# Two-layer hybrid trunk on eight cores: the shift of the second layer's norm moves from GpSimd to VectorE, and the transposes follow two blocks behind

**Trace summary.** The page is one execution under the profiler, slowest core; times in us unless marked ns, Lnnn a source line. Parts: engine busy times, 40 slices in busy tenths (PEclk is TensorE's granted clock), DMA queues, the critical chain, the costliest instruction groups (busy, mean ns, idle before and its releaser), DMA issues.

```text
span 1474.6 us, 34923 instructions; the slowest of 8 cores (1467.8 to 1474.6 us)
## 1 busy us (share of the span) xinstructions
PE 1274.2 (86%) x13032; PEld 791.4 (54%) x13116; DVE 875.6 (59%) x1534; ACT 697.4 (47%) x1350; POOL 415.6 (28%) x520
## 2 busy tenths in 40 slices
PE   3777799988799987999967759999887999889998
PEld 3444344566478876544433533446645778764443
DVE  1457599353855556535593767973556656663556
ACT  2457797545144443322234778964442544432220
POOL 1124211052545443200032440003435454421000
PEclk9899899999899999999988989999998999999999
DMA  9912566171000004476415127023400000065562
GB/s 189 196 29 45 59 81 81 29 86 17 1 17 18 17 3 74 67 120 83 52 26 86 25 31 100 1 33 44 58 1 16 3 18 17 19 100 70 74 86 115
DMA packets 83029, 80.60 MB, mean 55 GB/s; under 512 B 7856, under 2 KB 75568, under 8 KB 82864
## 3 DMA queue, kind: packets, MB, share of 16 engines
q0 software_dynamic: 62656, 58.04, 30.0%
q1 hardware_dynamic: 20208, 20.31, 4.5%
HBM read 125.62 MB, written 10.75 MB: 92 GB/s over the span
## 4 chain that ended last, share of the span: by engine, by line
PE 64%; DVE 14%; issue 8%; ACT 7%; DMA 3%; POOL 2%; DVEq 0%; SPq 0%; ACTq 0%; POOLq 0%
PE pp L892 9%; PE pp L797 5%; PE pp L495 5%; PE pp L803 5%; PE pp L883 4%; PE pp L577 3%; PE ps L614 3%; DVE arena L1286 3%; DMA x<-xin 3%; DVE arena L1294 3%; PE ps L892 3%; PE pp L659 2%; DVE scr L1477 2%; PE pp L641 2%; PE pp L928 2%
## 5 line engine op out<-in xcount | busy, mean ns | idle before, releaser
L1099 ACT ACTIVATE arena<-pp 128x1024 bf16<-128x1024 f32 x160 | 161.4, 1023 | 19.7 <-PE pp L577 13.2
L892 PE MATMUL pp<-hT,wr 128*128 128x512 bf16 x580 | 138.6, 379 | 0.6
L1286 DVE TENSOR_TENSOR arena<-pp,arena 128x512 f32<-128x512 f32 (+2 forms) x121 | 79.0, 653 | 91.0 <-ACT arena L1248 84.6
L1477 DVE RECIPROCAL scr<-ps 64x512 f32<-64x512 f32 x32 | 107.4, 3355 | 29.7 <-PE ps L614 29.2
L1248 ACT ACTIVATE arena<-pp 128x512 f32<-128x512 f32 x74 | 44.2, 597 | 150.6 <-PE pp L892 150.6
L577 PE MATMUL pp<-arena 100*128 100x512 bf16 x320 | 98.6, 391 | 9.4 <-ACT arena L1099 3.6
L1297 DVE TENSOR_REDUCE arena<-scr 128x8 f32<-128x768 f32 (+2 forms) x68 | 50.5, 743 | 81.1 <-ACT scr L1126 75.9
L614 PE MATMUL ps<-arena 128*128 128x512 bf16 x308 | 93.8, 384 | 1.6 <-issue 0.4
L892 PEld LDWEIGHTS pp<-hT,wr 128*128 128x128 bf16 x592 | 57.9, 98 | 69.4
L1829 POOL DMA_DIRECT2D wr<-w_in x32 | 28.8, 903 | 200.6 <-PE pp L883 94.6
L495 PE MATMUL pp<-hT,wr 128*128 128x512 bf16 x303 | 71.9, 392 | 6.2 <-ACT hT L985 4.5
(11 more groups left out here) (364 smaller groups left out, 3084.7 us busy)
## 6 DMA issues: line engine op xcount, KB each, us to landing
wr<-w_in POOLq DMA_DIRECT2D x28, 1024.0 KB, 12.9
wm<-w_mod POOLq DMA_DIRECT2D x16, 512.0 KB, 5.7
wr<-w_br POOLq DMA_DIRECT2D x6, 1024.0 KB, 12.6
wr<-w_mod POOLq DMA_DIRECT2D x4, 1024.0 KB, 25.5
x<-xin SPq DMA_DIRECT2D x8, 512.0 KB, 26.9
wr<-w_o POOLq DMA_DIRECT2D x4, 1024.0 KB, 14.2
y<-x SPq DMA_DIRECT2D x8, 512.0 KB, 2.6
nckv<-arena SPq DMA_DIRECT2D x16, 128.0 KB, 1.7
```

What stands on the lines that cost most here:

```text
L892: x = pe.matmul(out=gl[:], lhsT=wgp[:, kc, (oc_ % 4) * 128:(oc_ % 4 + 1) * 128], rhs=hT[:, kc, hf * 512:(hf + 1) * 512], start=(kc == 0), ...
L1099: act.activation(out=PT[idx % 3], in_=SP2.tile("S", l, idx)[:], func=AF.Exp, scale=SC).then_inc(*act_attn.up(("PT", l, idx)))
L1286: return dve.tensor_tensor(out=out, in0=in0, in1=in1, op=op)
L1477: dve.reciprocal(out=rden[own], in_=po[ones]).then_inc(*dve_attn.up())
```

**Old kernel.**

| | us |
|---|---|
| median of 3 runs | 1476.61 (1475.06 to 1477.06) |
| the profiled execution | 1476.12 |
| its span, slowest core (6) | 1474.6 |
| other cores | 1467.8 to 1472.3 |
| mean granted TensorE clock | 0.962 to 0.966 |
| busy on core 6: PE / DVE / ACT / POOL | 1274.2 / 875.6 / 697.4 / 415.6 |
| output loop and norm of layer 2 | about 731 to 787 |

**Reference program.**

```python
def _rms(x, g):
    y = xf * lax.rsqrt(jnp.mean(xf * xf, axis=-1, keepdims=True) + EPS)
    return (y * g).astype(x.dtype)

def _layer(x, mod, p, cache=None):
    shift, scale, gate = jnp.split(mod, 3, axis=-1)
    h = _rms(x, p['norm_g']) * (1 + scale) + shift
    proj = h @ p['w_in']
    (cq, ckv, krope, z_a, qkv_b, ga, gb, z_b, cu, cv, z_c, gl) = jnp.split(proj, split_pts, axis=-1)
    ...                                   # o_a attention, o_b gated DeltaNet, o_c chunked gMLP
    br = jnp.stack([o_a * silu(z_a), o_b * silu(z_b), o_c * silu(z_c)], axis=2)
    yb = jnp.einsum('btnw,nwd->btnd', br, p['w_branch'])
    y = jnp.sum(sigmoid(gl) * yb, axis=2) @ p['w_o']
    return x + gate * y

for l in range(DEPTH):                    # DEPTH = 2
    yp, ... = _layer(yp, mod_ctx, p)      # 16 x 256 context tokens
    ys, _ = _layer(ys, mod_lat, p, ...)   # 4 x 1024 latent tokens
```

**Patch.** VectorE adds the shift right behind the scaling, in a second instruction that waits for the first, and writes hb itself; xs becomes one buffer in place of two. GpSimd has no arithmetic in this stretch and only issues loads, now in the same order in both layers: za, wA0, wA1, wuq, wkv, where layer 2 had za, wA1, the adds of blocks 0 to 6, wA0, the add of block 7 and the rest. TensorE places the transposes of block tb - 2 behind the output projection of block tb, so those of block 5 come in the loop's last turn.

```diff
--- before.py
+++ after.py
@@ -136,7 +136,7 @@
             signal("act_" + s) for s in ("mod", "norm", "a", "attn", "b", "c", "gdn", "merge"))
         dve_mod, dve_norm, dve_a, dve_attn, dve_b, dve_c, dve_gdn, dve_merge = (
             signal("dve_" + s) for s in ("mod", "norm", "a", "attn", "b", "c", "gdn", "merge"))
-        pool_a, pool_gdn, pool_b, pool_c, pool_norm = (signal("pool_" + s) for s in ("a", "gdn", "b", "c", "norm"))
+        pool_a, pool_gdn, pool_b, pool_c = (signal("pool_" + s) for s in ("a", "gdn", "b", "c"))
 
         d_const, d_tab, d_row, d_rowp, d_y = (signal("d_" + s, 16) for s in ("const", "tab", "row", "rowp", "y"))
         d_x = [signal("d_x%d" % i, 16) for i in range(8)]
@@ -343,7 +343,7 @@
         gsb = r.buf([2, 512])
         mtmp = r.buf([2, 512])
         g_row, s_row = r.buf([1024]), r.buf([1024])
-        xs = [r.buf([1024]) for _ in range(2)]
+        xs = r.buf([1024])
         hb = [x[:, 512:1024].bitcast(BF16) for x in (scr, scr2)]
 
 
@@ -477,7 +477,7 @@
 
             def norm_hT(tb):
                 ps = bank(TRB, ("hT", tb), act_norm, ("hT", 1, tb))
-                w.wait_ge(*pool_norm.at("hb", tb))
+                w.wait_ge(*dve_norm.at("hb", tb))
                 for kc in range(8):
                     x = pe.transpose(out=ps[:, kc * 128:(kc + 1) * 128], in_=hb[tb % 2][:, kc * 128:(kc + 1) * 128], identity=identb[:])
                 x.then_inc(*pe_norm.up(("hT", tb)))
@@ -927,10 +927,9 @@
                         for kc in range(8):
                             x = pe.matmul(out=ps[:], lhsT=mT[:, kc, tb * 128:(tb + 1) * 128], rhs=wo[:, kc, :], start=(kc == 0), stop=(kc == 7))
                         x.then_inc(*pe_merge.up(("y", l, tb, hh), ("used", l, ("wo", hh)), ("end", l)))
-                    if l == 0 and tb >= 3:
-                        norm_hT(tb - 3)
+                    if l == 0 and tb >= 2:
+                        norm_hT(tb - 2)
                 if l == 0:
-                    norm_hT(5)
                     silu_zT(1, "za", pe_a, act_a, (0,))
                     norm_hT(6)
                     norm_hT(7)
@@ -1331,9 +1330,11 @@
 
             def norm_xs(tb):
                 norm_root(1, tb)
+                stt(xs, x32[:, tb, :], stat[:, 8 + tb:9 + tb], g_row, ALU.mult, ALU.mult).then_inc(*dve_norm.up(("xs", tb)))
+                w.wait_ge(*dve_norm.now())
                 if tb >= 2:
-                    w.wait_ge(*pool_norm.at("hb", tb - 2))
-                stt(xs[tb % 2], x32[:, tb, :], stat[:, 8 + tb:9 + tb], g_row, ALU.mult, ALU.mult).then_inc(*dve_norm.up(("xs", tb)))
+                    w.wait_ge(*pe_norm.at("hT", tb - 2))
+                tt(hb[tb % 2], xs, s_row, ALU.add).then_inc(*dve_norm.up(("hb", tb)))
 
             def mod_row(i):
                 w.wait_ge(*pe_norm.at("row", i))
@@ -1972,26 +1973,10 @@
                     w.wait_ge(*pe_mod.at("modh", *before))
                 pool.dma_start(out=wm[:], in_=w_mod[l][:, k * 256:(k + 1) * 256].rearrange("(k p) c -> p k c", p=128)).then_inc(*d_wm.up(("wm", l, k)))
 
-            def norm_hb(tb):
-                w.wait_ge(*dve_norm.at("xs", tb))
-                if tb >= 2:
-                    w.wait_ge(*pe_norm.at("hT", tb - 2))
-                pool.tensor_tensor(out=hb[tb % 2], in0=xs[tb % 2], in1=s_row, op=ALU.add).then_inc(*pool_norm.up(("hb", tb)))
-
             for k in range(4):
                 load(0, ("mod", k))
             for l in range(2):
-                if l:
-                    load(l, "za")
-                    load(l, "wA1")
-                    for tb in range(7):
-                        norm_hb(tb)
-                    load(l, "wA0")
-                    norm_hb(7)
-                    rest = ("wuq", ("wkv", 0), ("wkv", 1))
-                else:
-                    rest = ("za", "wA0", "wA1", "wuq", ("wkv", 0), ("wkv", 1))
-                for name in rest:
+                for name in ("za", "wA0", "wA1", "wuq", ("wkv", 0), ("wkv", 1)):
                     load(l, name)
                 w.wait_ge(*d_tab.at("tab", 0))
                 w.wait_ge(*act_norm.at("hT", l, 7))
```

**After the run.** About level: a run takes 0.35% less time than it did.

The kernel after takes 1471.14 us (median of 6 runs) where the kernel before takes 1476.84 us (median of 6 runs); the ratio is 0.9965, with a 95% interval of 0.995 to 0.998. It is faster by 5.7 us by these medians, by 5.2 us by the ratio, and by 3 to 7.4 us by the interval. One run in each six was slower (1614.42 us before and 1516.07 after, there with the cores of one die at a lower clock); the medians of six hold it, while the ratio, its interval and the averages over several runs further down leave such runs out. In the profiled executions the slowest core's span went from 1474.6 to 1470.3 us.

The account below looks back on a forecast made before the run. The prediction took VectorE to pace the stretch between the layers, at 6.22 us a block. Block 5's earlier rows (-2.6 us) and half the possible clock gain (-1.0) sum to -3.6 us: 1473.0 us, range 1469.8 to 1476.6.

Parts of the forecast that it names:

- VectorE's period: Between the layers, VectorE's period per block falls from 6.22 to about 5.9 us, 0.3 us less.
- The loop's pace and block 5's rows: The loop's end stands about where it stood; block 5's rows are done near 770.5 instead of 773.1, 2.6 us earlier.
- The clock: TensorE's idle before block 5's transposes falls 5.6 to about 1.7 us; up to 2 us off the projection, half counted.
- the 3.6 us forecast: Sum for the stretch between the layers: 2.6 us from block 5's earlier rows and 1.0 us from the clock.
- Block 7: Block 7 is ready near 779, before TensorE asks; the second projection half's start moves with the rest.
- The loads: GpSimd's queue asks for wA0 ahead of wA1; both should still land before about 790, where the first use is.

**Why the forecast of 1473.0 us was nearly right.**

**Main cause.** The gain comes from ending a collision. While GpSimd added the shift (2.34 us a block), VectorE's residual add of two SBUF operands took 2.39 us where it takes 0.69 us alone: 1.70 us lost a block, against 1.33 us that the shift's add costs on VectorE itself. With GpSimd made to add once a block into a buffer that nobody reads, beside the kernel after, a residual add took 2.06 us again and the time rose to 1481.72 us. TensorE's order is not the cause: with the kernel after and its transposes put back to three blocks behind, the time was 1471.43 us, the whole gain, and with the kernel before and its transposes alone moved to two blocks behind it was 1476.75 us, no gain. A smaller part is that the add itself is shorter on VectorE, 1.23 us in place of 2.34. The kernel before with both gated multiplies ahead of both residual adds took 1470.58 us, but that run does not show the collision alone: of the 0.98 us that its period fell, 0.4 is a shorter collision and 0.6 is independent instructions following each other more closely.

The Trainium skill, SBUF — State Buffer, section "Who interferes with whom", says that VectorE and GpSimd share a port pair as an exclusive lock, that an instruction with two SBUF inputs contends with a GpSimd instruction that reads SBUF, and that whichever starts first holds it for the whole instruction. The traces agree in these points: before, the residual add that began at 765.05 ended at 767.44, 0.55 us behind the end of GpSimd's add (764.55 + 2.34 = 766.89); beside the spare add, a multiply with one operand in PSUM took 0.68 us wholly inside GpSimd's add; and where VectorE began 0.03 us ahead, GpSimd's record grew to 3.40 us.

**VectorE's period.** Forecast: it loses 1.7 us of collision and gains one 128x1024 add at about 1.3 us plus a wait of 0.1, so 6.22 falls to about 5.9 us. Measured: 5.85 us; with the shift left out 4.52, so the add costs 1.33. Right.

**The loop's pace and block 5's rows.** Forecast: the first block pays its add without having had a collision, the shorter periods give that back, so the loop ends where it did, and the shifted rows of block 5, which TensorE must transpose before it goes on to the projection za, are ready 2.6 us sooner. Measured on core 6, from the first gated multiply: block 6's turn begins at 32.31 us against 32.36 before (764.87 - 732.56 and 764.26 - 731.90), and block 7's at 38.16 against 38.58, so 0.4 us were won by then. The forecast's own terms, 1.3 us paid and 1.8 given back, leave 0.5 us, which it did not count. The rows are ready 2.96 us sooner (38.25 against 41.21). Of these, 1.77 us come inside block 6's turn, from its first multiply to block 5's scaling (3.25 against 5.02 us), which is the collision; 1.14 us come from there to the rows (2.69 against 3.83 us), since VectorE's add takes 1.23 us where GpSimd's took 2.34. The Trainium skill, GPSIMD Engine Reference, section 4.1, calls elementwise work with two inputs on GpSimd about 2x slower than on VectorE; 2.34 against 1.23 us is 1.9x. The mechanism was right and its size 0.4 us too small. The loop's last residual add starts 2.1 us sooner (773.10 - 732.56 = 40.54 against 774.56 - 731.90 = 42.66 us), since the last turn has lost its collision and its add of the shift comes only behind the residual adds; taken as the loop's end, that was not forecast.

**The clock.** Forecast: TensorE's idle before block 5's transposes falls from 5.6 to about 1.7 us (measured 1.79), and if the clock stays up the first half of za gets up to 2 us back; half of that was counted. This step was incomplete. The first half did get all of it, 6.9 us in place of 8.7. But the low clock did not vanish: it moved to the start of za's second half, which, with the little behind it, went from 8.2 to 9.7 us. With 0.4 us from the transposes themselves, which now also run at full clock (0.44 us from their start to the projection's, 0.81 before), 0.7 us were left in place of the 1.0 forecast. With the transposes three blocks behind, all else as after, the halves took 8.7 and 8.2 us, and TensorE was through with za at 59.9 us in place of 59.2, with the same time (1471.43 us). That one half gains what the other loses is no rule: with both gated multiplies ahead of both adds the halves took 8.2 and 9.7 us, both with some low clock. So the 3.6 us forecast for the stretch from the first gated multiply to the first projection behind za were measured there (59.2 against 62.8 us), but 3.0 of them are the rows' and 0.7 the clock's, not 2.6 and 1.0. The two misses cancel, so that the sum agrees to 0.1 us is partly luck.

**Block 7.** Forecast: its rows are ready near 779 us, before TensorE asks. Measured: ready at 779.52 us, and its transposes began at 780.26 us, behind a wait of 1.35 us for ScalarE's copy. Right.

**The loads.** Forecast: wA0 and wA1, now asked for one behind the other, both land before their first use. Measured: the first projection that uses wA0 waited 0.94 us for ScalarE (791.82) and not for weights, and with the loads in the old order it started at 59.1 us against 59.2, so the order costs nothing that shows.

**What is left.** The timed runs give 5.7 us by the medians and 5.2 by the ratio (3 to 7.4 by the interval), the stretch 3.6. From its end on the cores take 678.5 us on average before and 678.2 after, so the stages behind give 0.3 us at most. In the two profiled executions the mean span of the eight cores fell by only 2.8 us (1470.8 to 1468.0), since after the change they reached the loop 1.3 us later (730.6 against 729.3 us on average), in stages that the change does not touch. More runs settle part of it: over 26 runs of the kernel before the mean core took 1471.2 us and over 5 of the kernel after 1467.1, a gain of 4.1 us, near the 3.6 of the stretch; the mean core varies by 0.6 to 0.7 us (standard deviation) from run to run. The slowest core lay 3.1 us over the mean before and 2.4 after, another 0.7 us. Whether that 0.7 belongs to the change is left open: in the run with the transposes three blocks behind and in the one with both multiplies first, which have the same gain, it lay 3.0 over. So of the 1.9 us by which the forecast lies over the measured median, 0.5 is the mean core, within its scatter, 0.7 is the slowest core's distance from it, and the rest is the difference between the medians of six and these averages.

**What to carry to other kernels.**

When GpSimd takes elementwise work off a VectorE that sets the pace, look for VectorE instructions with two SBUF operands in the time that GpSimd's runs: if one of them grows by more than the work would cost on VectorE (here 1.70 against 1.33 us a block), take the work back, or put VectorE's instructions with a PSUM operand into that time (here the order was worth as much as the change, 0.4 us a block by a shorter collision and 0.6 by instructions that no longer wait for each other). Both together were not run. Give a faster producer its credit as latency to the first consumer behind the loop as well as in the period. And do not count a clock gain of TensorE past the next idle stretch: here 1.8 us came back and 1.5 us went again half a projection further on.

**What the runs showed of the hardware.**

- The low clock moved and didn't vanish. After the change TensorE had 0.61 us busy in the 3 us before 782 us, at full clock, and the 4 us behind that were granted 0.57. With the transposes three blocks behind, much the same gap in front of the second half of za (transposes of 0.61 us each, waits of 1.35 and 1.25 us) was followed by 4 us at full clock; there the low clock had come 14 us earlier, behind 5.25 us of idle. So the gap just ahead of a stretch did not decide alone what clock it got. Nor did an earlier low stretch decide it: with both gated multiplies ahead of both adds, the slowest core was granted 0.52 from 767 to 771 us, full clock from 771 to 780, and 0.63 from 780 to 784. What decides it stays open.
- The record of a GpSimd instruction holds the time in which it is held up: a 128x1024 add is 2.34 us by its record in the kernel before and 3.40 us when VectorE's add of 1.22 us starts 0.03 us before it.
- A residual add of 0.69 us that began inside GpSimd's add ended 0.54 to 0.56 us behind the end of GpSimd's record, wherever it had begun: in all 48 cases of the kernel before on eight cores (begun 0.49 to 0.57 us in, 2.33 to 2.40 us long) and in all 48 with the spare add (begun 1.82 to 1.90 us in, 2.05 or 2.06 us long).
- Two VectorE multiplies of 128x512 that do not wait for each other took 1.28 us together, and the next instruction began 1.20 us behind the first; with a wait between them each takes 0.79 us to the next start.
